# Two MLPs of a decoder step as seven half-size block products in two stages

**Trace summary.** How to read it: one execution, slowest core, us unless ns; L and a number is a source line. 1 busy time by engine, 2 the same in 40 slices (tenths; PEclk the granted TensorE clock), 3 DMA queues, 4 the chain that set the end, 5 groups by cost and what they waited for, 6 DMA issues and landing times. The chain is left out here.

```text
span 3618.8 us, 44774 instructions
## 1 busy us (share of the span) xinstructions
PE 3306.3 (91%) x17479; PEld 2593.1 (72%) x17479; DVE 1765.0 (49%) x3075; ACT 1492.6 (41%) x2581; POOL 156.1 (4%) x168
## 2 busy tenths in 40 slices
PE   8869988876988999999999999998988999999996
PEld 6724643444786799899887677675786799899785
DVE  5576996623335444444444431066335444444443
ACT  6454553622344433433443431154334433433443
POOL 0021110033000000000000000012000000000000
PEclk9989998997989999999999999998999999999998
DMA  3123104056031433333352210012120433333353
GB/s 105 24 61 84 47 23 131 1 192 239 1 119 39 133 130 117 122 134 117 128 163 82 65 35 25 23 25 81 33 96 30 157 128 117 123 133 117 128 163 106
DMA packets 226199, 341.94 MB, mean 94 GB/s; under 512 B 34376, under 2 KB 163120, under 8 KB 225989
## 3 DMA queue, kind: packets, MB, share of 16 engines
q1 hardware_dynamic: 214212, 297.13, 25.4%
q0 software_dynamic: 11776, 41.95, 3.5%
HBM read 328.56 MB, written 10.19 MB: 94 GB/s over the span
## 5 line engine op out<-in xcount | busy, mean ns | idle before, releaser
L650 DVE TENSOR_TENSOR s_mlp_w2l<-s_mlp_w2b,s_mlp_w2h 128x1024 fp32r<-128x1024 f32 x192 | 235.2, 1226 | 582.3 <-ACT s_mlp_w2h L536 582.3
L179 PE MATMUL ps<-s_mlp_xl,s_mlp_w1h 128*128 128x384 f32 (+1 forms) x1536 | 497.3, 324 | 1.9 <-DVE s_mlp_xl L668 1.9
L181 PE MATMUL ps<-s_mlp_xh,s_mlp_w1h 128*128 128x384 f32 (+1 forms) x1536 | 494.3, 322 | 0.0
L180 PE MATMUL ps<-s_mlp_xh,s_mlp_w1l 128*128 128x384 f32 (+1 forms) x1536 | 493.6, 321 | 0.0
L536 ACT CAST s_mlp_w2h<-s_mlp_w2b 128x1024 fp32r<-128x1024 f32 x192 | 201.5, 1050 | 586.5 <-PE ps L181 586.4
L179 PE MATMUL ps<-s_mlp_w2l,s_mlp_hh 128*128 128x512 f32 x1024 | 404.5, 395 | 20.5 <-DVE s_mlp_hl L687 16.2
L181 PE MATMUL ps<-s_mlp_w2h,s_mlp_hh 128*128 128x512 f32 x1024 | 402.1, 393 | 0.0
L180 PE MATMUL ps<-s_mlp_w2h,s_mlp_hl 128*128 128x512 f32 x1024 | 402.1, 393 | 0.0
L179 PEld LDWEIGHTS ps<-s_mlp_xl,s_mlp_w1h 128*128 128x128 f32 x1536 | 288.3, 188 | 34.6 <-issue 28.4
L180 PEld LDWEIGHTS ps<-s_mlp_xh,s_mlp_w1l 128*128 128x128 f32 x1536 | 288.3, 188 | 6.2
L181 PEld LDWEIGHTS ps<-s_mlp_xh,s_mlp_w1h 128*128 128x128 f32 x1536 | 288.2, 188 | 0.0
(11 more groups left out here) (564 smaller groups left out, 5815.6 us busy)
## 6 DMA issues: line engine op xcount, KB each, us to landing
s_mlp_w1b<-w_ff SPq DMA_DIRECT2D x96, 1024.0 KB, 6.0
s_mlp_w2b<-w_ff SPq DMA_DIRECT2D x96, 1024.0 KB, 8.1
x_kb<-cache_mem_k SPq DMA_DIRECT2D x16, 512.0 KB, 6.7
x_vb<-cache_mem_v SPq DMA_DIRECT2D x2, 4096.0 KB, 21.3
s_orows_raw<-w_in_odd SPq DMA_DIRECT2D x32, 256.0 KB, 3.1
s_convsel_w<-w_in_even SPq DMA_DIRECT2D x12, 512.0 KB, 3.9
x<-x_prompt SPq DMA_DIRECT2D x8, 512.0 KB, 5.7
ev_mixT<-w_in_even SPq DMA_DIRECT2D x16, 256.0 KB, 4.2
```

The costliest lines, as they stand in the source:

```text
L179: nc.tensor.matmul(out, ah, bl, start=first, stop=False, skip_group_check=True)
L180: nc.tensor.matmul(out, al, bh, start=False, stop=False, skip_group_check=True)
L181: return nc.tensor.matmul(out, ah, bh, start=False, stop=last, skip_group_check=True)
L650: nc.vector.tensor_tensor(w2l[:, s % RING], w2b[:, c % 3, s % FC, :], w2h.bitcast(F32)[:, s % RING], ALU.subtract).then_inc(low2, 1)
```

**Old kernel.**

- time, median of 3 runs: 3614.99 us (3612.64 to 3624.05)
- span of the profiled execution: 3618.8 us
- TensorE busy: 3306.3 us, 91%
- VectorE busy: 1765.0 us, 49%
- ScalarE busy: 1492.6 us, 41%
- GpSimd busy: 156.1 us, 4%
- HBM read, written: 328.56 MB, 10.19 MB
- mean granted TensorE clock: 0.957

**Computes.**

```python
def rmsnorm(x, g):
    x32 = x.astype(F32)
    y = x32 * lax.rsqrt(jnp.mean(x32 * x32, axis=-1, keepdims=True) + NORM_EPS) * g.astype(F32)
    return y.astype(x.dtype)

def sq_relu_mlp(xn, w1, w2):
    return jnp.square(jax.nn.relu(xn @ w1)) @ w2
```

**Change tried.** The 1024 prompt tokens, the model width, the hidden width and the output width are each cut in two, and each of the two products of an MLP is computed as seven products of half-size blocks in place of eight (Strassen). Sums of blocks are made ahead of the products, and each product is added into one or more of the four output blocks. One stage becomes two. `stage_up` computes the hidden activations and writes them to HBM (`hidden`, 16 MB). `stage_down` reads blocks of them and of w_ff2 for four groups of products, the groups with one or two products each. The 32 sample tokens are multiplied directly, in `stage_up`, without a split into parts. x is written to HBM as the last cross-attention product stage adds it, its place in SBUF is used by `stage_up`, and `stage_down` reads it back. In the last layer each x tile is stored as soon as it is added, and the storing stage is gone. GpSimd squares the hidden activations and takes some of the sums.

```diff
+def stage_out(nc, G, name, src, K, weight, gain, scratch=None, rows=False, state=None, spill=None):
...
+            for i, t in enumerate(tails if spill is not None else ()):
+                sp.wait_ge(added, i + 1)
+                sp.dma_start(spill.xd[t * P:t * P + ROWS[t], :], G.x[0:ROWS[t], t, :]).then_inc(spill.x_spilled, 16)
 
...
-def stage_mlp(nc, G, name, gain_in, w1, w2, gain):
...
+PAIRS = DFF // P // 2
+ORDER = (2, 4, 5, 3, 1, 7, 6)
+FINAL_AT = {4: 2, 3: 1, 7: 0, 6: 3}
+ACT_READS = {2: 1, 4: 1, 5: 1, 3: 0, 1: 0, 7: 0, 6: 0}
+DVE_READS = {2: 0, 4: 1, 5: 1, 3: 2, 1: 2, 7: 1, 6: 1}
+
+
+def stage_up(nc, G, name, gain, w1, w2, U):
+
+    items = [(j, pi) for pi in range(7) for j in range(2)] + [(j, pi) for j in range(2, PAIRS) for pi in range(7)]
+    NI = len(items)
...
+    halves = [(NT, 0), (NT, 1), (0, 0), (1, 0), (0, 1), (2, 0), (1, 1), (3, 0), (2, 1), (3, 1)]
+    halves += [(t, hf) for t in range(4, NT) for hf in range(2)]
+    tiles = [NT] + list(range(NT))
+    FIRST, LEFT, ALL_X = 8, 10, len(halves)
+    ups = {8: 2} | {7 * j + 1: j + 1 for j in range(2, PAIRS - 1)}
+    trs = {2: 0, 4: 1, 10: 2} | {7 * j + 3: j + 1 for j in range(2, PAIRS - 1)}
...
+        def quadrant(j, i, k):
+            return raw(j)[:, 4 * k:4 * k + 4, i, :]
+
+        def w_full(n):
+            j, pi = items[n]
+            return quadrant(j, *{1: (1, 1), 2: (1, 0), 3: (0, 0), 4: (1, 1), 5: (0, 1), 6: (1, 0), 7: (0, 1)}[ORDER[pi]])
+
+        def x_block(k, m, u):
+            return xn[:, 4 * k + 2 * u:4 * k + 2 * u + 2, 512 * m:512 * m + 512]
+
+        def x_full(pi, u):
+            return x_block(*{1: (1, 1), 2: (0, 0), 3: (0, 1), 4: (1, 0), 5: (1, 1), 6: (0, 1), 7: (1, 0)}[ORDER[pi]], u)
+
...
+            def load2(j):
+                sp.dma_start(rows2[:, j % 2], w2v[:, :, j, :]).then_inc(w2_in[j % 2], 16)
+
+            def store(f):
+                n, j, q = finals[f]
+                i, m = divmod(q, 2)
+                sp.wait_ge(h_done, f + 1)
+                sp.dma_start(hv[i, j, :, m, :], bufs[:, j % 2, 1 + q, :]).then_inc(U.stored[j % 2], 16)
...
+            def item(n):
+                j, pi = items[n]
+                p = ORDER[pi]
+                if j == 0:
+                    pe.wait_ge(b_low, 2 * pi + 2)
+                pe.wait_ge(w_low, n + 1)
+                if n in (3, 4):
+                    pe.wait_ge(gained, ALL_X)
+                if n >= NBANK:
+                    pe.wait_ge(a_read, act_reads(n - NBANK + 1))
+                    pe.wait_ge(d_read, dve_reads(n - NBANK + 1))
+                for k in range(4):
+                    ins = times3(nc, G.ps[:, n % NBANK, :], wh[:, n % RING, k, :], wl[:, n % RING, k, :], bh[p][:, k, :], bl[p][:, k, :],
+                                 k == 0, k == 3)
+                ins.then_inc(product, 1)
+
...
+            keep_warm(nc, G, 0, 9)
+            for e in range(10):
+                turn(e)
+            up_sample(0)
+            up_sample(1)
+            keep_warm(nc, G, 2, 4)
+            for n in range(NI):
+                if n == 1:
+                    for e in range(10, 14):
+                        turn(e)
+                if n == 2:
+                    for e in range(14, 18):
+                        turn(e)
+                if n in ups:
+                    up_sample(ups[n])
+                if n in trs:
+                    turn_sample(trs[n])
+                if n in downs:
+                    down_sample(downs[n])
+                item(n)
+            down_sample(PAIRS - 1)
 
         @block.scalar
         def _(act):
...
+            def evict(n):
+                j, pi = items[n]
+                p, par = ORDER[pi], j % 2
+                if p not in (2, 4, 5):
+                    return
+                act.wait_ge(product, n + 1)
...
+                nc.scalar.copy(dst, G.ps[:, n % NBANK, :]).then_inc(a_read, 1)
+
+            def rectify(f):
+                n, j, q = finals[f]
+                act.wait_ge(d_read, dve_reads(n + 1))
+                v = bufs[:, j % 2, 1 + q, :]
+                nc.scalar.activation(v, v, ACT.Relu).then_inc(rectified, 1)
...
+        def _(pool):
+            pool.wait_ge(gained, LEFT)
+            for u in range(2):
+                nc.gpsimd.tensor_tensor(x_block(1, 0, u), x_block(1, 0, u), x_block(0, 0, u), ALU.subtract).then_inc(b_sum, 1)
...
+            for f, (n, j, q) in enumerate(finals):
+                pool.wait_ge(rectified, f + 1)
+                v = bufs[:, j % 2, 1 + q, :]
+                nc.gpsimd.tensor_tensor(v, v, v, ALU.mult).then_inc(h_done, 1)
 
         @block.vector
...
+            def low_x(pi, u):
+                p = ORDER[pi]
+                dve.wait_ge(b_high, 2 * pi + u + 1)
+                nc.vector.tensor_tensor(bl[p][:, 2 * u:2 * u + 2, :], x_full(pi, u), bh[p].bitcast(F32)[:, 2 * u:2 * u + 2, :],
+                                        ALU.subtract).then_inc(b_low, 1)
+
+            def sum_w(n):
+                j, pi = items[n]
+                p = ORDER[pi]
+                if p in (3, 4):
+                    return
...
+                other = quadrant(j, *{2: (1, 1), 5: (0, 0), 1: (0, 0), 7: (1, 1), 6: (1, 1)}[p])
+                nc.vector.tensor_tensor(w_full(n), w_full(n), other, ALU.subtract if p in (7, 6) else ALU.add).then_inc(w_sum, 1)
+
+            def low_w(n):
+                dve.wait_ge(w_high, n + 1)
+                nc.vector.tensor_tensor(wl[:, n % RING], w_full(n), wh.bitcast(F32)[:, n % RING], ALU.subtract).then_inc(w_low, 1)
+
+            def evict(n):
+                j, pi = items[n]
+                p, par = ORDER[pi], j % 2
+                T, C00, C01, C10, C11 = (bufs[:, par, b, :] for b in range(5))
+                m = G.ps[:, n % NBANK, :]
+                if p == 2:
+                    return
+                dve.wait_ge(product, n + 1)
+                if p == 4:
+                    if j >= 2:
+                        dve.wait_ge(U.stored[par], 64 * (j // 2))
+                    dve.wait_ge(a_read, act_reads(place[j, 4] + 1))
+                    nc.vector.tensor_tensor(C10, m, T, ALU.add).then_inc(d_read, 1)
+                elif p == 5:
+                    dve.wait_ge(a_read, act_reads(place[j, 5] + 1))
+                    nc.vector.tensor_tensor(C00, C00, m, ALU.subtract).then_inc(d_read, 1)
+                elif p == 3:
+                    dve.wait_ge(a_read, act_reads(place[j, 5] + 1))
+                    nc.vector.tensor_tensor(C01, C01, m, ALU.add).then_inc(d_read, 1)
+                    nc.vector.tensor_tensor(C11, m, T, ALU.subtract).then_inc(d_read, 1)
...
+def stage_down(nc, G, name, w2, gain, U, out=None):
+
+    RAW, RING = 5, 3
+    GROUPS = ((5, 1), (3, 6), (7, 4), (2,))
+    steps = [(g, j) for g in range(4) for j in range(PAIRS)]
+    N = len(steps)
+    LAST = 3
+    tails = [NT] + list(range(NT))
+    with Stage(nc, name) as S:
+        hi, lo = (S.sb(x, [P, RING, 4, 512], F32R) for x in ("hi", "lo"))
+        full = S.sb("full", [P, RAW, 5, 512])
+        Y = S.sb("Y", [P, 2, 4, D])
+        moved = S.sb("moved", [P, 4, 512])
+        gB = S.sb("g", [P, D])
+        yg = S.sb("yg", [P, 2, D])
+        junk = S.sb("junk", [P, D])
...
+        def _(sp):
+            def load(s):
                 g, j = steps[s]
+                F, sem = full[:, s % RAW], w_in[s % RAW]
+                if s >= RAW:
+                    sp.wait_ge(low, s - RAW + 1)
+                if g == 0:
+                    sp.wait_ge(U.stored[j % 2], 64 * (j // 2 + 1))
+                    sp.dma_start(F[:, 0:2], hv[:, 1, j]).then_inc(sem, 16)
+                    sp.dma_start(F[:, 4], hv[:, 0, j, 0]).then_inc(sem, 16)
+                    sp.dma_start(F[:, 2], wv[:, 1, j, 1]).then_inc(sem, 16)
+                    sp.dma_start(F[:, 3], wv[:, 0, j, 0]).then_inc(sem, 16)
...
+            if out is not None:
+                for i, t in enumerate(tails):
+                    sp.wait_ge(added, i + 1)
+                    dst = out[1] if t == NT else out[0][t * P:(t + 1) * P, :]
+                    sp.dma_start(dst, G.x[0:ROWS[t], t, :]).then_inc(stored, 16)
...
+            def product(s, q, a):
+                g, j = steps[s]
+                A, B = (q, 2 + q) if g < 3 else (0, 1)
+                if j == 0:
+                    bank_free(g, 4 * q + a)
+                tok = slice(a * P, (a + 1) * P)
+                return times3(nc, G.ps[:, 4 * q + a, :], hi[:, s % RING, A, tok], lo[:, s % RING, A, tok],
+                              hi[:, s % RING, B, :], lo[:, s % RING, B, :], j == 0, j == PAIRS - 1)
+
+            keep_warm(nc, G, 0, 9)
+            for s in range(N - LAST):
+                g, j = steps[s]
+                pe.wait_ge(low, s + 1)
+                for q in range(len(GROUPS[g])):
+                    for a in range(4):
+                        ins = product(s, q, a)
+                        if j == PAIRS - 1:
+                            ins.then_inc(gdone, 1)
+                if j < PAIRS - 1:
```

(216 more changed lines are left out.)

598 lines of the change are left out of this document (359 added, 239 removed).

**Estimate beforehand.** The prediction took TensorE to bound both MLPs, so only matmul count and exposed ends matter: 107 us less per layer, net of new ends and tail savings 63 and 68 us, 3615 - 131 = 3484 us, range 3440 to 3560.

**Outcome.** Change in run time: -2.4%.

The changed kernel takes 3527.66 us (median of 4 runs, 3524.89 to 3531.4), and the one before, timed beside it, 3613.81 us. The ratio is 0.9756, with a 95% interval of 0.9743 to 0.9769: 86 us less, where 131 had been forecast.

The account below looks back on a forecast made before the run.

Parts of the forecast that it names:

- TensorE bounds both stages, and seven products cost 306 us in each: Up and down stages: only matmul count and exposed ends matter; 1344 matmuls of 0.228 us per stage, 306 us.
- The samples cost about 35 us: Up stage: the 32 sample tokens, now multiplied apart, add about 35 us.
- Matmuls and samples together: Both MLP stages: some 650 us against 757, 107 us less for each layer.
- 25 us for turning tiles and splitting at the start of the up stage: Up start: ten half tiles turned instead of six, seven operands split; VectorE 6.2 us per product pair, TensorE 5.5; 25 us.
- 20 us between the stages: Between up and down: TensorE drains, loads, sums and splits again, costing 20 us.
- 5 us in down, for the turnover of banks: Down stage: bank turnover costs 5 us.
- VectorE and ScalarE keep up in down, with 3.7 and 2.1 us of a step of 5.5: Down stage: side sums and evictions fit, VectorE 3.7 us and ScalarE 2.1 us of each 5.5 us step.
- Tail 7 us shorter, store hidden for 10 us: Kernel end: tail 7 us shorter; the last layer hides most of its store, 10 us more.
- A slower kernel, if down got only 175 GB/s: Down reads at one weight load's rate instead of 247 GB/s: 431 us, kernel about 3735 us; slower overall given 0.06.
- The sum: Whole kernel: about 63 us gained in layer 0 and 68 in layer 1, 3615 - 131 = 3484 us.

Follow-up runs that it names:

- Two edits: Changed kernel with ten activation sums on VectorE (alone 3502.02 us) and all eighteen half tiles turned before the first product (alone 3515.55 us); together 3507.84 us, ratio 0.9690.

**Why the prediction was right in direction and too high in its gain.**

The main cause of the measured outcome is the smaller number of matmuls, 2688 of 512 columns for each layer where the work of 3072 stood before, in stretches where TensorE hardly waits: they take 117 us less for each layer, and some 80 us of new waits, starts and sample matmuls take most of that back. What each layer won and lost, from the trace of the second MLP (before to after, us; before, a matmul is counted up to the start of the next, less the 10.3 us in which TensorE was idle in that stretch; the samples' share in the stretch of the first 14 products is estimated at 5, of which 4.0 are distances between starts in the trace; before, the samples shared their up product with the prompt's tokens):

| term | before | after | difference |
|---|---|---|---|
| matmuls of the products | 728.5 | 2688 x 0.2275 = 611.5 | -117 |
| sample matmuls, with what they hold up | 17.2 | 45 | +28 |
| waits and turned tiles among the products; after, in up, with the lower clock | 13.5 | 30.3 | +17 |
| between the two stages | 0 | 19.3 | +19 |
| waits and lower clock in the down products | 0 | 12.8 | +13 |
| ahead of the first product | 19.8 | 22.4 | +3 |
| behind the last matmul | 28.0 | 17.1 | -11 |
| sum | 807.0 | 758.5 | -48.5 |

Of the 117 us, 87 are the eighth that the seven products save: 3072 - 2688 = 384 matmuls of 512 columns at 0.2275 us. The other 30 are an estimate by difference: some 11 are the samples' columns that rode in the up products before (768 matmuls, 32 columns in each), and the rest is what narrower matmuls, starts behind waits and the lower clock cost there.

That a matmul costs its whole distance was shown by adding matmuls and nothing else. In the stretch behind the first 14 products, 168 of them lengthened 307.6 us to 345.8, 0.227 us each.

Point by point:

- **TensorE bounds both stages, and seven products cost 306 us in each.** Right. The products of the down stage took 318.6 us, in a stretch where TensorE was busy for 312.61 us.
- **The samples cost about 35 us.** Too small: some 45 us. One of their groups of eight stands in the trace with 1.06 us, as it did before, and the products behind them start late besides. Matmuls and samples together were forecast to take 107 us less; they took 103 us less, 656.5 against the 759.2 us from the first product before to the last.
- **25 us for turning tiles and splitting at the start of the up stage.** Too small by about 8 us: 30.3 us in its first 14 products and 2.6 ahead of them. The reason was missed. I priced VectorE at 6.2 us for a pair of products, from splits of 1.23 us measured with GpSimd idle. The change puts ten sums on GpSimd in just that stretch, and there VectorE's 0.68 us instructions with both inputs in SBUF took up to 2.9 us. TensorE waited up to 8.0 us, and four of the 14 products took 4.4 to 5.3 us instead of 2.7 behind such waits. With the ten sums moved to VectorE, the kernel took 3502.0 us instead of 3527.7, so this placement alone costs 26 us, more than half of the 45 us that the forecast gain was short. With the sums left out it took 3484.7 us. Nothing waited for a sum's result, so it is VectorE's standing still that cost the time.
- **20 us between the stages.** Right: 19.3 us. Down starts with its loads, sums and splits in turn.
- **5 us in down, for the turnover of banks.** The turnover took about 2 us. But down lost 12.8 us: 5.4 are three waits in the last group, and most of the rest is the lower clock at the start and behind waits, which the forecast did not price.
- **VectorE and ScalarE keep up in down, with 3.7 and 2.1 us of a step of 5.5.** Right for the steps of two products: in the first 106 us TensorE was busy throughout, though VectorE worked 4.4 us of each step and ScalarE 2.2, as its splits of 2048 elements took up to 3.4 us instead of 2.3 beside GpSimd. It was wrong for the last group, where a step is one product of 2.7 us. There a split of 1024 elements took VectorE 2.3 us, and every other step had an addition to x of 3.2 us, beside GpSimd, where 1.2 and 1.3 us stand with GpSimd idle; TensorE's three waits name these splits. No run moved that work.
- **Tail 7 us shorter, store hidden for 10 us.** The store was right: with all stores put behind the last addition, the stretch behind the last matmul grew from 17.1 to 27.3 us. The tail proper was 1 us shorter and not 7. It has GpSimd scaling each tile while VectorE finishes the one before, and three of VectorE's last four large instructions took 3.3 to 3.5 us instead of 1.28. That is some 6 us, about what the forecast missed. Their overlap with GpSimd is seen in the trace; no run moved this work.
- **A slower kernel, if down got only 175 GB/s.** It did not come about. Down moved 243 GB/s over its 318.6 us, with 304 GB/s and a DMA share of 0.88 in its first 106 us, and TensorE was busy for all of those. The 175 GB/s, from one load's time to landing, was one transfer's time to landing and not the rate of many at once. The first 106 us of down:

```profile
3194.00:3300.00 106.00, 106.00 (x459) 87.56 (x460) 85.27 (x54) 42.39 (x31) 35.55 (x22) 0.98 0.88 304
```

- **The sum.** The terms given for the second layer add up to 74 us, not the 68 written, and those for the first to 64, not 63. Measured were 48.5 and 37.8 us. In the second layer the 25.5 us between are 4 for matmuls and samples, 8 at the start of up, 8 in down and 6 in the tail; the 20 us between the stages were met.

VectorE in the last group of down, an addition to x and then two splits:

```profile
3475.38 3.23 DVE L1170 SCALAR_TENSOR_TENSOR x<-s_down_yg,st,x 128x1024 f32<-128x1024 f32 x1
3478.54 4.52 DVE L1118 TENSOR_TENSOR s_down_lo<-s_down_full,s_down_hi 128x1024 fp32r<-128x1024 f32 x2
```

The last three large VectorE instructions of the tail, after, and GpSimd's beside them:

```profile
3514.86 3.46 DVE L1170 SCALAR_TENSOR_TENSOR x<-s_down_yg,st,x 128x1024 f32<-128x1024 f32 x1
...
3519.62 3.46 DVE L1170 SCALAR_TENSOR_TENSOR x<-s_down_yg,st,x 128x1024 f32<-128x1024 f32 x1
...
3523.19 1.28 DVE L1170 SCALAR_TENSOR_TENSOR x<-s_down_yg,st,x 128x1024 f32<-128x1024 f32 x1
```

```profile
3514.90 2.34 POOL L1080 TENSOR_TENSOR s_down_yg<-s_down_Y,s_down_g 128x1024 f32<-128x1024 f32 x1 [2.42 <-DVE s_down_Y L1152]
3519.66 2.34 POOL L1080 TENSOR_TENSOR s_down_yg<-s_down_Y,s_down_g 128x1024 f32<-128x1024 f32 x1 [2.42 <-DVE s_down_Y L1152]
```

The 2.2 us by which the first two exceed the third are nearly the 2.34 us of a GpSimd instruction that starts at the same time.

**What to carry to other kernels.**

Count what a rewrite removes from the engine that never waits; that part arrives in full. Then price each new start and end with the engines as they will share that stretch, and not with durations measured while a neighbour was idle: work moved to an idle GpSimd can cost VectorE more than doing it itself, and 26 of 3528 us hung on ten such sums in each layer. Two edits that shorten the same wait are not added up: 26 and 12 us alone gave 20 us together, by the medians.

**What the runs showed of the hardware that was not expected.**

- A VectorE instruction with two SBUF inputs stood still for about the length of a GpSimd instruction: 0.68 us became up to 2.9 us beside sums of 2.8 us, 1.28 became 3.46 us beside 2.34 us. One that reads PSUM kept its 0.68 us. That is what the Trainium skill says (SBUF — State Buffer, section "Who interferes with whom"), and it was overlooked in the forecast.
- In the head, with a mean granted clock of 0.82 between its levels of 1.2 and 2.4 GHz, the product of 12 matmuls behind a wait of 4.1, 8.0 or 4.2 us took 5.3, 5.3 or 5.0 us instead of 2.7. Behind a wait of 3.3 us it took 4.4, and behind one of 3.1 us 2.8. So the wait of 8.0 us cost 10.6.
- DMA engines of this core moved 304 GB/s for 106 us at a busy share of 0.88 while all four compute engines worked, with matmuls at their usual distance.
